# A decoder layer with 64 experts: the shared expert's second products before the expert loop instead of in its middle

### What is the reference?

```python
def moe_ffn(h, router_w, router_bias, w1, w3, w2, sw1, sw3, sw2):
    ...
    w = jnp.take_along_axis(scores, eidx, axis=1)
    w = w / jnp.sum(w, axis=-1, keepdims=True) * ROUTE_SCALE
    dense_gates = jnp.sum(jax.nn.one_hot(eidx, N_EXPERTS, dtype=jnp.float32) * w[..., None], axis=1)
    ...
        a = jnp.einsum('td,edf->tef', tc, w1)
        b = jnp.einsum('td,edf->tef', tc, w3)
        hid = jax.nn.silu(a) * b * gc[:, :, None].astype(tc.dtype)
        return jnp.einsum('tef,efd->td', hid, w2)
    ...
    shared = jnp.einsum('tf,fd->td', jax.nn.silu(t @ sw1) * (t @ sw3), sw2)
    return (routed + shared).reshape(B, S, D)
```

### What was edited?

The four transposes, ScalarE's copy and the eight products with the shared second weights move from between the halves of the expert loop to the place ahead of it. The first product of each output bank now opens the accumulation, and the four products with zeros are gone. On VectorE the last cast of the modulation (`cast_out(7)`) and the shared hidden products come earlier, ahead of the gate computation.

```diff
--- before.py
+++ after.py
@@ -605,6 +605,10 @@
                 act.activation(gathered_row(0, k), bank[B_FIRST[k % 2]][:, :].rearrange("p (m s) -> p m s", m=GROUP), ACT.Copy)\
                    .then_inc(S["gath_read"], 1)
 
+            act.wait_ge(S["sh_T"], 1)
+            act.activation(hidT_s[:, :, :, :].rearrange("p b j t -> p (b j t)"), bank[B_GATH][:, :], ACT.Copy)\
+               .then_inc(S["sh_TT"], 1)
+
             def body(use):
                 for m in range(BODY_PAIRS):
                     n = use * BODY_PAIRS + m
@@ -634,9 +638,6 @@
 
             with act.Fori(0, SPLIT) as use:
                 body(use)
-            act.wait_ge(S["sh_T"], 1)
-            act.activation(hidT_s[:, :, :, :].rearrange("p b j t -> p (b j t)"), bank[B_GATH][:, :], ACT.Copy)\
-               .then_inc(S["sh_TT"], 1)
             act.wait_ge(S["npass_done"], 1)
             passes = act.value_load(n_pass[0:1, 0:1], min_val=1, max_val=MAX_PASS)
             with act.Fori(SPLIT, passes * BODIES) as use:
@@ -975,8 +976,15 @@
             for m in range(GROUP):
                 build(m, 2 * m, m)
             passes_needed()
+            cast_out(7)
             for m in range(GROUP, BODY_PAIRS):
                 build(m, 2 * m, m)
+
+            for tb in range(TB):
+                dve.wait_ge(S["sh_sig"], tb + 1)
+                link(dve.tensor_tensor(hid_s[:, tb, :], hid_s[:, tb, :], bank[5 + tb][:, 0:FF], ALU.mult))
+                dve.tensor_tensor(hid_s[:, tb, :], hid_s[:, tb, :], bank[5 + tb][:, FF:2 * FF], ALU.mult)\
+                   .then_inc(S["sh_hid"], 1)
 
             link(dve.tensor_tensor(gt[:, :, :], score[:, :, :], picked[:, :, :], ALU.mult))
             link(dve.tensor_reduce(wsum[:, :], gt[:, :, :], AX, ALU.add))
@@ -990,14 +998,7 @@
                 link(dve.tensor_copy(turner[:, r, 4:P + 4], ident))
                 pair_gates(r, 2 * r)
 
-            cast_out(7)
             dve.memset(y_part[1][:, :].bitcast(F32), 0.0).then_inc(S["y_split"], 2)
-            for tb in range(TB):
-                dve.wait_ge(S["sh_sig"], tb + 1)
-                link(dve.tensor_tensor(hid_s[:, tb, :], hid_s[:, tb, :], bank[5 + tb][:, 0:FF], ALU.mult))
-                dve.tensor_tensor(hid_s[:, tb, :], hid_s[:, tb, :], bank[5 + tb][:, FF:2 * FF], ALU.mult)\
-                   .then_inc(S["sh_hid"], 1)
-
             def body(use):
                 for m in range(BODY_PAIRS):
                     n = use * BODY_PAIRS + m
@@ -1327,15 +1328,22 @@
                     pe.wait_ge(S["gath_read"], k - 1)
                 gather(0, k, B_FIRST[k % 2])
             pe.wait_ge(S["npass_done"], 1)
-
+            pe.wait_ge(S["sh_hid"], TB)
+            for tb in range(TB):
+                for j in range(2):
+                    ins = pe.transpose(bank[B_GATH][:, (2 * tb + j) * P:(2 * tb + j + 1) * P], hid_s[:, tb, j::2], ident)
+            ins.then_inc(S["sh_T"], 1)
+            pe.wait_ge(S["gath_read"], KD)
+            pe.wait_ge(S["cast_read"], 8)
+            pe.wait_ge(S["sw2_in"], 16)
+            pe.wait_ge(S["sh_TT"], 1)
+            for k in range(4):
+                tb, hf = k // 2, k % 2
+                for j in range(2):
+                    mm(bank[B_OUT[k]][:, :], hidT_s[:, tb, j, :],
+                       shared_w2[:, j * D + hf * 512:j * D + (hf + 1) * 512], j == 0, False)
             pe.wait_ge(S["give_read"], 1)
             pe.wait_ge(S["clear_done"], 1)
-            pe.wait_ge(S["cast_read"], 8)
-            pe.wait_ge(S["y_split"], 2)
-            pe.wait_ge(S["gath_read"], KD)
-            for k in range(4):
-                mm(bank[B_OUT[k]][:, :], give[:, 1, 0, :], y_part[0][:, 0:512], True, False)
-            pe.wait_ge(S["sh_hid"], TB)
 
             def scatter(b, k, stop=False):
 
@@ -1393,18 +1401,6 @@
             with pe.Fori(0, SPLIT) as use:
                 body(use)
 
-            pe.wait_ge(S["gath_read"], 2 * BODY_PAIRS * SPLIT + KD)
-            for tb in range(TB):
-                for j in range(2):
-                    ins = pe.transpose(bank[B_GATH][:, (2 * tb + j) * P:(2 * tb + j + 1) * P], hid_s[:, tb, j::2], ident)
-            ins.then_inc(S["sh_T"], 1)
-            pe.wait_ge(S["sw2_in"], 16)
-            pe.wait_ge(S["sh_TT"], 1)
-            for k in range(4):
-                tb, hf = k // 2, k % 2
-                for j in range(2):
-                    mm(bank[B_OUT[k]][:, :], hidT_s[:, tb, j, :],
-                       shared_w2[:, j * D + hf * 512:j * D + (hf + 1) * 512], False, False)
             passes = pe.value_load(n_pass[0:1, 0:1], min_val=1, max_val=MAX_PASS)
             with pe.Fori(SPLIT, passes * BODIES) as use:
                 body(use)
```

### Where does the old version spend its time?

How to read it: one execution, slowest core, us unless ns; L and a number is a source line. 1 busy time by engine, 2 the same in 40 slices (tenths; PEclk the granted TensorE clock), 3 DMA queues, 4 the chain that set the end, 5 groups by cost and what they waited for, 6 DMA issues and landing times.

```text
span 818.8 us, 9553 instructions
## 1 busy us (share of the span) xinstructions
PE 779.3 (95%) x3502; PEld 444.1 (54%) x3502; DVE 288.6 (35%) x754; ACT 179.4 (22%) x351; POOL 15.6 (2%) x26
## 2 busy tenths in 40 slices
PE   4799999999998889999999999999999999999992
PEld 2478888888884445445445444453445445444451
DVE  1119493854455583222212222221222212222225
ACT  2222411100000412222212222121212212222122
POOL 0200001000000030000000000000000000000000
PEclk9899999999999979999999999999999999999997
DMA  9999518695969132999999999997999999999931
GB/s 344 371 348 363 161 60 267 193 365 171 357 237 387 79 152 103 400 421 418 421 421 421 421 422 423 422 422 314 381 420 422 420 421 421 423 422 422 422 131 51
DMA packets 73405, 270.99 MB, mean 331 GB/s; under 512 B 4424, under 2 KB 33232, under 8 KB 48416
## 3 DMA queue, kind: packets, MB, share of 16 engines
q1 hardware_dynamic: 71664, 264.26, 82.2%
q0 software_dynamic: 1408, 6.21, 2.1%
q10 hardware_dynamic: 304, 0.13, 0.1%
HBM read 269.52 MB, written 1.05 MB: 330 GB/s over the span
## 4 chain that ended last, share of the span: by engine, by line
PE 90%; DVE 4%; DMA 3%; SPq 1%; ACT 1%; issue 1%; DVEq 0%; ACTq 0%
PE bank L1064 89%; DMA ring<-ada_w_dram 2%; SPq L355 1%; PE bank L1376 1%; DMA reg<-reg 1%; DVE part L917 0%; DVE reg L928 0%; DVE x_sb L1047 0%; DVE part L1046 0%; DVE part L740 0%; DVE h_hT L1055 0%; ACT h_hT L648 0%; PE bank L1137 0%; DVE reg L926 0%; ACT L651 0%
## 5 line engine op out<-in xcount | busy, mean ns | idle before, releaser
L1064 PE MATMUL bank<-ring,h_hT 128*64 128x512 f32 (+2 forms) x1120 | 256.2, 583 | 0.0
L1064 PEld LDWEIGHTS bank<-ring,h_hT 128*64 128x64 f32 (+1 forms) x1120 | 92.5, 142 | 156.2 <-issue 154.5
L1064 PE MATMUL bank<-h_hT,ring 128*128 128x256 f32 x704 | 157.5, 383 | 1.8 <-ACT h_hT L466 1.8
L1064 PEld LDWEIGHTS bank<-h_hT,ring 128*128 128x128 f32 x704 | 134.9, 192 | 21.3 <-ACT h_hT L466 2.2
L1064 PE MATMUL bank<-ring,turned 128*64 128x512 f32 x512 | 116.9, 598 | 0.0
L1027 DVE TENSOR_TENSOR y_part<-bank,y_part 128x512 fp32r<-128x512 f32 x64 | 44.2, 691 | 134.7 <-ACT y_part L631 101.9
L1006 DVE TENSOR_TENSOR reg<-reg,bank 128x256 f32<-128x256 f32 x32 | 13.5, 421 | 205.2 <-ACT reg L620 205.2
L1064 PE MATMUL bank<-take,h_part 128*128 128x512 f32 x288 | 81.9, 410 | 0.0
L1064 PE MATMUL bank<-y_part,give 128*128 128x512 f32 x268 | 72.4, 392 | 2.3 <-DVE y_part L1027 1.5
L1064 PEld LDWEIGHTS bank<-ring,turned 128*64 128x64 f32 x512 | 33.9, 136 | 66.4 <-issue 66.4
L620 ACT ACTIVATE reg<-bank 128x256 f32<-128x256 f32 x32 | 12.3, 383 | 210.8 <-PE bank L1064 210.8
(11 more groups left out here) (219 smaller groups left out, 429.2 us busy)
## 6 DMA issues: line engine op xcount, KB each, us to landing
ring<-exp_w_dram SPq DMA_DIRECT2D x192, 1024.0 KB, 11.3
ring<-ada_w_dram SPq DMA_DIRECT2D x24, 1024.0 KB, 12.2
ring<-w_in_dram SPq DMA_DIRECT2D x24, 1024.0 KB, 12.8
ring<-w_branch_dram SPq DMA_DIRECT2D x4, 1024.0 KB, 12.5
ring<-w_out_dram SPq DMA_DIRECT2D x4, 1024.0 KB, 8.1
ring<-shared_w_dram SPq DMA_DIRECT2D x2, 1024.0 KB, 14.0
reg<-ada_bp_dram POOLq DMA_DIRECT2D x3, 512.0 KB, 8.5
x_sb<-x_dram SPq DMA_DIRECT2D x1, 1024.0 KB, 5.0
```

The lines of the kernel that those rows point to most:

```text
L1064: return pe.matmul(o, lhsT, rhs, start=start, stop=stop, skip_group_check=True)
```

### How long did it take before?

| | |
|---|---|
| time before, median of 3 runs | 819.78 us (818.0 to 819.91) |
| profiled execution, its own time | 820.59 us |
| its span | 818.8 us |
| mean granted TensorE clock | 0.981 |
| PE (TensorE matmul) busy | 779.3 us (95%) |
| DVE (VectorE) busy | 288.6 us (35%) |
| ACT (ScalarE) busy | 179.4 us (22%) |
| HBM read | 269.52 MB |

### What happened to the run time?

New time over old: 0.996, so close to no change.

The kernel after takes 815.68 us (median of 5 runs, 815.36 to 817.34), the kernel before 819.78 us (818.0 to 821.41): a ratio of 0.996, 95% interval 0.9942 to 0.9978. On a second occasion, with more runs, it was 817.28 us (815.56 to 818.9, 12 runs) against 819.65 us (817.53 to 821.39, 29 runs), ratio 0.9964 (0.995 to 0.9978).

The account below looks back on a forecast made before the run. TensorE was taken to bound the expert loop; 6.7 us more in front and 8.5 us less in the middle sum to -1.8 us. The forecast was 818.1 us, range 816.2 to 820.2.

Parts of the forecast that it names:

- the case that was given 0.24: Whole kernel: the changed kernel is faster by over 0.3%, chance 0.24.
- the one that was given 0.69: Whole kernel: the time changes by no more than 0.3% either way, chance 0.69.
- the sum of -1.8 us: Whole kernel: 6.7 us added ahead of the loop less 8.5 us saved in its middle.
- TensorE bounds the loop: Expert loop: TensorE is the bound, at 14.80 us a pair in the first half, without idle time just before the middle.
- What the block costs in the middle: Between the loop's halves: transposes, copy wait and f32 products take 8.56 us of TensorE's path, which disappear.
- What it costs in front: Behind the gathers' end at 317.45 us: the same 8.56 us, so the loop opens at 326.0, 6.7 us later.
- VectorE off the path: VectorE's reordering costs nothing: its first result in the loop is needed over 7 us after the loop opens.
- The register read between the halves: Middle of the loop: only expert products now precede the read; expected hidden, but up to a microsecond could show.
- The way to a slower time: Expert loop: without the middle pause weight transfers fall behind, giving 822.5 us; slower by over 0.3% had chance 0.07.
- The prediction's price: Expert loop: a pair's 6.29 MB takes 14.94 us at 421 GB/s; 32 pairs lose 0.14 us each, 4.5 us.
- its condition: Expert loop: the slowdown comes only if the weight ring's lead gives out early without the pause in the middle.

### Why was the prediction right, and where its sizes were off?

The prediction said: a little faster, by 1.8 us, to 818.1 us, with 816.2 to 820.2 as range and 0.69 for a change within 0.3%. The change made the kernel faster. By the median of the first five runs it took 815.68 us, 4.1 us less than before (819.78), half a microsecond below that range; with 12 runs of it and 29 of the kernel before it was 817.28 against 819.65 us, 2.37 us less. Whether the change lies beyond 0.3%, the case that was given 0.24, or within it, the one that was given 0.69, the runs leave open: both ratios, 0.996 and 0.9964, are a little beyond, but their intervals reach to 0.9978, the second medians are 0.29% apart, and the part that the traces give to the change, 2.28 of 818.8 us, is 0.28%. The stated 818.1 is also 0.1 us more than the time before and the sum of -1.8 us give.

**The main cause.** The kernel saves the four products with zeros, about 1.0 us, and hides the wait of 0.78 us for ScalarE's last gathered copy ahead of them. The shared expert's products cost TensorE nearly the same before the loop as in its middle; because they now open the accumulation, nothing else has to, and the shared transposes, which don't need that copy, run while it is made. With the block moved but the zero products and their waits kept, the kernel took 819.20 us, and the loop opened 18.31 us after the first gather instead of 16.39: 1.92 us for the zeros and the wait together; no run took them apart. Moving alone was worth 0.38 us by the trace, and its ratio of 0.9996 (0.9982 to 1.001) can't be told from none.

**TensorE bounds the loop: right.** The prediction read it from a busy TensorE and a mean of 14.80 us for each of the first sixteen pairs; without the step into the block it is 14.79 in every trace. With the middle block left out altogether the kernel took 8.76 us less (810.89 against 819.65), and the loop up to its last pair 458.45 us instead of 467.16.

**What the block costs in the middle: right in kind, 0.2 us too small.** It was put at 8.56 us, from the start of the transposes to the next expert product, and at 8.5 in the sum. Measured from pair to pair it is 8.71 us. Of the difference of 0.15 us, 0.10 is in the step into the transposes, which a reading that begins with them leaves out: they start 3.58 us after the second products of the pair ahead (556.08 - 552.50), where the next pair otherwise starts after 3.48. The other 0.05 us no row shows.

**What it costs in front: 6.43 us, not 6.7.** The prediction laid the same 8.56 us behind the end of the gathers at 317.45. In the trace after, the transposes start at 314.68, before the gathers' row ends at 306.75 + 8.09 = 314.84, and expert products begin 8.46 us after the transposes' start. So 0.16 us of overlap had been missed, and the block itself is 0.1 us shorter here, in its transposes (their row takes 0.63 us, in the middle 0.74). It was right that the last gathered copy no longer costs a wait of its own: ScalarE ends it at 315.48, behind the transposes but before the shared products start at 316.11. The wait for the copy of the shared values, 0.80 us, comes with the block as it did in the middle (0.78). Both errors, too much in front and too little in the middle, had the same sign: the sum is 6.43 - 8.71 = -2.28 us instead of -1.8. These are the terms in which the prediction's size was off.

**VectorE off the path: right.** With VectorE's new order alone the kernel took 819.90 us against 819.65, ratio 1.0003 (0.9989 to 1.0016), and the loop opened 9.95 us after the first gather, as before (9.96).

**The register read between the halves: hidden, as expected.** The prediction allowed up to a microsecond. In the trace after, the second half's first expert product begins 3.48 us after the second products of the pair before it (559.79 - 556.31), the same as within a half (781.59 - 778.11).

**The way to a slower time: didn't occur.** The fear was that without the pause the transfers fall behind. The DMA engines are indeed busy throughout, at 420 to 424 GB/s from the nineteenth slice on, and without the pause there is no slice any more in which they catch up; still no row of the loop shows TensorE waiting for weights. The Trainium skill, HBM Reference, Specifications (TRN2), puts a core that streams alone at about 425 GB/s, bounded by its 16 DMA engines; these traces, at up to 424, agree. The prediction's price was nearly right, its condition wasn't met: at 422 GB/s the 6.29 MB of a pair take 14.91 us by estimate, 0.12 more than the 14.79 us of a pair, but the ring, which is full when the loop opens (the DMA share is 0.00 from 315 to 331 us), has more lead than that uses up in 32 pairs. How much is left shows at the end. The last transfers end near 782.6 us in the trace after, 1 us behind the start of the last pair at 781.59; in the trace before they ended near 785.3, 1.2 us ahead of its start at 786.49. They carry second weights, which are needed only at 792.89 in the trace after.

**What the prediction left out: the spread ahead of the change.** The profiled execution of the kernel after was 4.9 us shorter, and 2.62 us of that lie ahead of the first gather. Most of them come from the granted clock, which in the execution of before was 0.50 (1.2 GHz) from 32 to 35 us and in that of after 1.00 (2.4 GHz); the 96 products that start there took 23.10 and 20.99 us, 2.11 us of the 2.62. It isn't the change's: in a second execution of the changed kernel the clock was 0.54 there, the products took 22.44 us, and the gathers began 1.94 us later than in its first, while the stretches that the change touches were the same to 0.01 us. The runs fit: those of the changed kernel gather near 815.6 and 817.4 us, but for one at 818.9. Three of the first five were at the shorter time, but only 4 of the 12 later ones; of the kernel before, one of the first five and 8 of 29 later ones lay near 817.8, and of the others in the 29 eleven near 819.6 and ten from 820.5 to 821.4. Level against level the kernels are 2.2 us apart (817.8 and 815.6, 819.6 and 817.4), which fits the 2.28 us; to the slowest ten the changed kernel has at most the one at 818.9, and what makes them is not shown. That the unprofiled runs fall into levels for the same reason is an inference from the profiled ones, and the mean granted clock of each run bears it out only in part: it was 0.985 or 0.986 in the eight short runs of the kernel before and 0.981 to 0.986 in its others, but 0.984 to 0.987 against 0.982 to 0.986 in the changed kernel. So the first medians made the gain look like 4.1 us by the share of runs at each level. The range, 2 us to either side, was a little too narrow for that.

### What carries over to other kernels?

- Where an accumulation is opened with zeros only so that everything later can add to it, look for a product that is due anyway and can come first; its cost stays, the opening's cost goes. A wait ahead of the opening goes only if the work that now comes first doesn't need what is waited for, as the transposes here don't. The move by itself gives next to nothing when the engine is the bound in both places (here 0.38 us by the trace): price the move and the saving separately.
- Before reading a gain of half a per cent from two profiles, cut both at the first instruction that the change can touch. Here 2.62 of 4.9 us lay ahead of that cut.
- A block between two stretches of a loop is priced from pair to pair, not from its own first row: the step into it belongs to it.

### What did the runs show of the hardware?

The fall of TensorE's clock around 30 us is not set by the code alone. From 23 to 32 us TensorE works in short bursts between waits, first for modulation weights (1.06 and 1.48 us in the kernel before), then for ScalarE (0.72 and 1.77 us). In the 3 us from 26 us on it had 1.76 us of matmul work in the kernel before and 1.89 in the kernel after, both at a clock of 1.00; in the next 3 us, with 0.96 and 0.66 us of work, the clock was 0.63 in the first and stayed at 1.00 in the second (windows of before, then after).

```profile
26.00:29.00 3.00, 1.76 (x16) 0.58 (x12) 0.34 (x2) 0.11 (x1) 0.00 (x0) 1.00 1.08 363
29.00:32.00 3.00, 0.96 (x4) 0.56 (x4) 1.35 (x5) 1.28 (x3) 2.44 (x6) 0.63 1.10 348
```

```profile
26.00:29.00 3.00, 1.89 (x16) 0.57 (x12) 0.34 (x2) 0.00 (x0) 0.00 (x0) 1.00 1.08 366
29.00:32.00 3.00, 0.66 (x4) 0.42 (x4) 1.49 (x5) 1.56 (x3) 2.37 (x5) 1.00 1.10 348
```

Of six profiled executions of programs that are the same in this stage, five had a clock of 0.50 to 0.58 in 32 to 35 us and one had 1.00, and the 96 products took 22.40 to 24.03 us against 20.99. In three of the five the clock had already been down once, to 0.50 to 0.59 from 26 to 29 us, and was back at 0.98 to 1.00 in the next 3 us. From 35 to 38 us, where it comes back, it was 0.50 to 0.99 in the five. The Trainium skill, TensorE: Matmul & The Clock Gate, section "What's actually happening", says of the rise to the upper level that its point varies from run to run of the same kernel. The five executions, of programs that are the same up to there, agree. The fall varies too: with the same code in both, the changed kernel had 0.54 and 1.00 in 32 to 35 us.
